# Sixteen VectorE dot products of a four-chunk ring, placed ahead of the first expert routing, with the load that waits for them

**Profile.** How to read it: one execution, slowest core, us unless ns; L and a number is a source line. 1 busy time by engine, 2 the same in 40 slices (tenths; PEclk the granted TensorE clock), 3 DMA queues, 4 the chain that set the end, 5 groups by cost and what they waited for, 6 DMA issues and landing times.

```text
span 1563.5 us, 25569 instructions
## 1 busy us (share of the span) xinstructions
PE 1425.0 (91%) x10080; PEld 1156.9 (74%) x10080; DVE 863.8 (55%) x2331; ACT 492.6 (32%) x1298; POOL 303.9 (19%) x277
## 2 busy tenths in 40 slices
PE   9999999998988888888888799999999999988887
PEld 7888999997888888888878748889755555444444
DVE  6678878878686767777775535722452222211212
ACT  2356323554444444444443411320211111111111
POOL 0000012454444444444455200000000000000000
PEclk9999999999999999999999999999999999999999
DMA  9956969999999999999999977677599999999997
GB/s 369 405 208 263 380 241 421 407 409 421 420 421 419 416 421 420 421 418 415 416 421 421 410 297 309 277 292 305 219 419 426 433 430 426 435 431 428 432 432 297
DMA packets 63828, 596.08 MB, mean 381 GB/s; under 512 B 7152, under 2 KB 8816, under 8 KB 16368
## 3 DMA queue, kind: packets, MB, share of 16 engines
q1 hardware_dynamic: 24416, 317.34, 48.9%
q0 software_dynamic: 39312, 277.37, 42.9%
HBM read 593.63 MB, written 1.05 MB: 380 GB/s over the span
## 4 chain that ended last, share of the span: by engine, by line
PE 59%; DMA 23%; DVE 12%; ACT 3%; issue 2%; POOL 0%; DVEq 0%; SPq 0%; POOLq 0%
PE bank L1120 15%; PE bank L773 12%; DMA weight_slabs<-in_w_moe 12%; DMA weight_slabs<-in_expert_uv,work 9%; PE bank L1329 5%; PE bank L1299 4%; PE bank L1179 3%; PE bank L1006 3%; DVE weight_slabs L2265 2%; PE bank L1358 2%; PE bank L921 2%; DMA gathered_rows<-in_expert_uv,work 2%; PE bank L1059 1%; DVE gathered_rows L2265 1%; PE bank L1345 1%
## 5 line engine op out<-in xcount | busy, mean ns | idle before, releaser
L1120 PE MATMUL bank<-work,gathered_rows 128*128 128x128 f32 x2048 | 260.7, 285 | 45.2 <-ACT work L1639 45.2
L1120 PEld LDWEIGHTS bank<-work,gathered_rows 128*128 128x128 f32 x2048 | 252.8, 200 | 55.8 <-ACT work L1639 52.6
L1120 PE MATMUL bank<-work,weight_slabs 128*128 128x128 f32 x2048 | 256.8, 283 | 36.9 <-ACT work L1639 36.9
L1120 PEld LDWEIGHTS bank<-work,weight_slabs 128*128 128x128 f32 x2048 | 248.7, 198 | 45.4 <-ACT work L1639 43.4
L2265 DVE CUSTOM_DVE_ANT_0 weight_slabs<-weight_slabs,work 128x1024 f32<-128x1024 f32 x128 | 155.4, 1224 | 76.6 <-DMA weight_slabs<-in_expert_uv,work 74.7
L2265 DVE CUSTOM_DVE_ANT_0 gathered_rows<-gathered_rows,work 128x1024 f32<-128x1024 f32 x128 | 155.0, 1223 | 73.6 <-DMA gathered_rows<-in_expert_uv,work 72.9
L1733 POOL DMA_INDIRECT weight_slabs<-in_expert_uv,work x128 | 155.6, 1216 | 176.2 <-PE bank L1120 172.2
L1733 POOL DMA_INDIRECT gathered_rows<-in_expert_uv,work x128 | 138.9, 1085 | 191.9 <-PE bank L1120 162.8
L773 PE MATMUL bank<-hT,weight_slabs 128*128 128x256 f32 x768 | 168.8, 380 | 0.0
L773 PEld LDWEIGHTS bank<-hT,weight_slabs 128*128 128x128 f32 x768 | 145.3, 190 | 21.5 <-issue 2.1
L2532 DVE COPY work<-bank 128x512 f32<-128x512 f32 x32 | 22.1, 691 | 242.9 <-PE bank L1287 242.9
(11 more groups left out here) (419 smaller groups left out, 1787.1 us busy)
## 6 DMA issues: line engine op xcount, KB each, us to landing
weight_slabs<-in_slabs SPq DMA_DIRECT2D x44, 2048.0 KB, 10.2
weight_slabs<-in_w_moe SPq DMA_DIRECT2D x19, 4096.0 KB, 31.1
weight_slabs<-in_w_moe SPq DMA_DIRECT2D x25, 2048.0 KB, 25.4
gathered_rows<-in_w_moe SPq DMA_DIRECT2D x9, 4096.0 KB, 34.5
dots_ring<-in_w_moe SPq DMA_DIRECT2D x10, 2048.0 KB, 32.1
weight_slabs<-in_slabs SPq DMA_DIRECT2D x16, 512.0 KB, 12.3
dots_ring<-in_slabs POOLq DMA_DIRECT2D x16, 512.0 KB, 7.5
gathered_rows<-in_slabs SPq DMA_DIRECT2D x8, 512.0 KB, 13.1
```

What stands on the lines that cost most here:

```text
L1120: ins = nc.tensor.matmul(ps[2 * t + c // 4][:, (c % 4) * P:(c % 4 + 1) * P], row_at[k][:, D + c * P:D + (c + 1) * P], diag[:, k, :], start ...
```

**Starting point.**

| what | value |
|---|---|
| time, median of three | 1563.24 us |
| the profiled execution's own time, and its span | 1565.34 us, 1563.5 us |
| PE busy, DVE busy | 1425.0 us (91%), 863.8 us (55%) |
| DMA | 596.08 MB, mean 381 GB/s |
| GB/s in the stretch from 220 to 360 us, first eight slices of 3.5 us | 9 63 248 323 351 426 435 421 |
| chain of waits from 270 to 460 us, largest shares | PE L1120 41.6%, DMA of rows into slabs 14.3% |

**Computes.**

```python
mod = silu(c_2) @ w_ada_2 + b_ada_2          # second block's modulation; bda0..bda3 are its first 16 columns of 128
# first block, after attention and the recurrent branch:
x  = x + gate1 * (y @ w_out)
h2 = rms_norm(x) * (1 + scale2) + shift2
q  = (h2 @ w_query).reshape(T, 8, 2, 128)    # 8 heads; w_query1 holds heads 2 and 3
s_top, i_top = top_k(einsum('thpd,hpnd->thpn', q, sub_keys), 16)
cand = s_top[:, :, 0, :, None] + s_top[:, :, 1, None, :]
best, pos = top_k(cand, 16)                  # 16 experts for each token and head
act = gelu(einsum('td,thkd->thk', h2, expert_u[idx]))
x  = x + gate2 * einsum('thk,thkd->td', softmax(best) * act, expert_v[idx])
```

**Modification.** The sixteen dots now stand as 3 (in attention), 4, 1, 4, 3 and 1, all with the condition row in `crow2`: a fourth dot before the first `attended_part`, one between the two parts, three in place of two before `residual_tile(0, 1)`, and one before the wait for `sca`. The two groups after the first routing are gone.

```diff
-        def ring_dots(count, row=crow2):
+        def ring_dots(count):
...
-        ring_dots(3)
+        ring_dots(4)
         attended_part("a", 0, 0)
+        ring_dots(1)
         attended_part("a", 0, 1)
...
         residual_tile(0, 0)
         unscaled(0)
-        ring_dots(2)
+        ring_dots(3)
         residual_tile(0, 1)
...
+        ring_dots(1)
         wait_emptied(dve, "sca")
         route(0, 0)
...
         V.nop().then_inc(y_ready, 1)
-        ring_dots(2, crow[:, :])
         gates(0)
         wait_emptied(dve, "ht1")
         for m in range(NPAIR):
             for r in range(TOPK):
-                if m == 0 and r == 1:
-                    ring_dots(2, crow[:, :])
```

More of the change, by code:

```diff
@@ L1815, in ring_dots @@
                 dve.wait_ge(ring_in[j % RING_CHUNKS], 16 * (j // RING_CHUNKS + 1))
-                V.tensor_tensor_reduce(out=w, in0=w, in1=row, scale=1.0, scalar=0.0, op0=ALU.mult, op1=ALU.add,
+                V.tensor_tensor_reduce(out=w, in0=w, in1=crow2, scale=1.0, scalar=0.0, op0=ALU.mult, op1=ALU.add,
                                        accum_out=mod[:, 1, at:at + 1]).then_inc(ring_done, 1)
```

**Predicted.** Bound by a TensorE-VectorE chain up to the first gathered rows, then by TensorE's rows and row transfers, nearly level. Between TensorE 2.1 us later and transfers 1 us gained, 0.9 us slower than 1563.2: 1564.1 us, range 1561.3 to 1567.0.

**After the run.** The edit hardly moved the run time (+0.24%).

The changed kernel takes 1567.41 us, the median of 13 runs from 1564.62 to 1570.31 us; the kernel before takes 1563.75 us in 13 runs beside them (1561.98 to 1566.81). The ratio is 1.0024 with an interval of 1.0016 to 1.0033: 3.7 us slower.

A forecast was written before the change was run, and what follows sets the result against it.

The forecast's parts named there:

- The fourth dot and the last one cost nothing: VectorE: the fourth dot fits its 1.20 us hole before the first attended part, the last the 2.09 us wait for first scores.
- The fifth dot waits for its data: Between the attended parts: chunk issued at 191.0 lands at 197.8, dot ends about 199.3, second part starts 1.6 us late.
- The third dot before the second residual adds 1.2 us: VectorE before the second residual: a third dot adds 1.2 us, since that place already waits 1.6 us for the ring.
- TensorE would come to row 1 later by 2.8 - 0.7 us: TensorE's chain up to row 1, the second gathered row: 2.8 - 0.7 = 2.1 us later.
- The 0.7 us: Before row 1: credit for four dots leaving VectorE, where TensorE stood idle 1.28 us before row 0 and 0.17 before row 1.
- The earlier transfer gives back about 1 us: Query matrix's 2 MB moves from 247.8 to about 228 us; by 237.5 us about 3.9 MB moved against 3.5: 1 us gained.
- "Something between" the two limits: Gathered rows: TensorE 2.1 us later and transfers 1 us gained alternate as limits, so 0.9 us slower overall.
- The prediction's faster case: Fifth chunk lands in time and the row stage follows transfers alone: 1563.2 - 2.7 = 1560.5 us; chance of faster 0.12.

**Why the prediction was wrong.**

The main cause, as the runs show it: the dots were put into VectorE's waits by their length, but two of them stand on the one chain that leads from attention through the second residual to the first gathered row. They delay it by 2.0 and about 1.3 us, 3.49 us with 0.2 us by which a ring chunk comes later still; in the profile TensorE's clock, low behind the longer wait, adds another 1.6 us; 0.7 us comes back where dots were taken away, and the row stage of over 600 us passes the rest on whole: 4.45 us at its start, 4.81 us at a row near 865 us. With the fifth dot alone moved away from between the attended parts the kernel took 1565.05 us, with one dot less before the second residual 1565.14 us, against 1567.41 us for the change and 1563.75 and 1564.14 us for the kernel before in the two series of runs. So the change cost 3.7 us where 0.9 us was forecast: the delay of TensorE was put at 2.1 us in place of 4.45, and part of it was taken to be forgiven, which it was not.

- **The fourth dot and the last one cost nothing: right.** They were to fit VectorE's waits, before the first attended part and before the first scores. The first part starts 3.84 us after TensorE's attended product before and after the change, and the routing behind the last dot is 5.13 us later, no more than TensorE's product behind the query, which stands ahead of it.
- **The fifth dot waits for its data: right, and a little too small.** The prediction said that its chunk, whose load is issued only after the dot four places earlier, would land at about 197.8 us and push the second part by 1.6 us. The trace has 7.41 us for the transfer, a wait of 2.90 us and a push of 2.00 us. With this dot moved to the wait for the first scores, the stretch on TensorE from the attended product to the first output product behind row 1, the second gathered row, fell from 66.13 to 64.06 us (61.68 before the change).
- **The third dot before the second residual adds 1.2 us: right.** The two dots there already waited for the ring, so a third one finds no free time. The first of the three dots came 2.2 us later, the residual 3.5 us, so 1.3 us more.
- **TensorE would come to row 1 later by 2.8 - 0.7 us, 1.6 and 1.2 us for these two dots less what the dots taken away give back: the step that failed most.** The 0.7 us was right in size (5.13 - 4.45), but in place of 2.8 us the delay ahead of it was 5.13: 3.49 us from VectorE, and 1.64 us because TensorE, after 2.32 us without work, ran the squares and the query product largely at the lower clock (a mean of 0.70 from 220 to 222 us and 0.50 to 224), which the sum did not have at all. With nine matmuls of a zero matrix in that wait the clock stayed at 1.00, and the stretch on TensorE from the attended product to the first output product behind row 1 fell from 66.13 to 64.35 us; the median time of 1565.64 us fits that, within the scatter of the runs. That the slow clock cost 1.64 us here is measured; that the wait brought it on is likely and not shown, as the clock held in one of three profiles with such a wait. The Trainium skill, page "TensorE: Matmul & The Clock Gate", Part 1, says that the engine's default is the lower clock and that activity releases it, and that the same kernel can show different numbers of slow matmuls from run to run; the traces fit both, without showing either for one kernel: full speed with the filler, and the clock fell behind waits of 2.32 and 2.26 us but not behind one of 2.34 us, each in a kernel of its own.
- **The earlier transfer gives back about 1 us: wrong.** The prediction had the query matrix move from about 228 us. It was issued at 229.6 us, behind a smaller load that waits for TensorE, and the first gather slid from 228.67 to 232.59 us. By 237.5 us 2.9 MB had moved after the change and 3.5 MB before it (the sums of five slices of 3.5 us). With the load put back to 248.2 us the time was 1567.43 us, against 1567.41: neither gain nor loss from its place is seen.
- **"Something between" the two limits, 0.9 us: wrong.** TensorE's chain sets the pace from the first rows on: it is 4.45 us late at the first output product behind row 1 and 4.81 us late at a row near 865 us. Full transfers from 237 us on were read as a second limit that would forgive part of the delay, and they forgave nothing. The prediction's faster case, 1560.5 us, takes off 2.7 us that it works out from no row; the fifth chunk, on whose landing in time it rests, did not land in time.

**What to carry to other kernels.**

A hole in an engine's timeline fits an instruction only if its data are there when the hole begins: a ring whose next load starts after an earlier dot needs its whole landing time, 7 us here, between the two. Before work is taken from behind a step and put ahead of it, look at which of the two the other engines wait for: VectorE was freed of 4.6 us behind the routing, where TensorE gained 0.7 us, and lost 3.5 us ahead of it, where TensorE came later by all of them. A wait of TensorE that grows, here from 0.83 to 2.32 us, can be followed by a slower clock and so cost more than its length, here 1.64 us in two of three profiles.

**What the runs showed of the hardware.**

A chunk of 512 KB landed 7.41 us after its issue where a load of 2 MB had been issued 1.6 us ahead of it and three more chunks came behind it; the shortest landing of such a chunk in this stretch is 4.1 us. The Trainium skill, page "DMA: Bandwidth & Descriptors", section on queues, rings and completion order, has each DMA engine take turns between the queues that it has work for; this trace fits that, since the queue of the 2 MB load moved 2.23 MB and the queue of the chunks 1.97 MB between 189 and 200 us, and a chunk beside others landed 3.3 us later than the shortest one did, though it does not show the turns themselves.

TensorE's clock, in a kernel that keeps the engine 91% busy, fell from 1.00 to 0.50 behind one idle stretch of 2.3 us, in two of three profiles, and was back at 1.00 some 3 us later (0.94 in the stretch from 224 us). The waits of 1.64 to 1.85 us ahead of the output product, about 20 us earlier, did not lower it in any of the profiles.

The length of a wait does not decide it alone, and such falls are not special to the change. Read in stretches of 2 us, the clock falls 12 to 14 times between 340 and 910 us in every profile, that of the kernel before included, where 13 falls leave it at the lower level for about 54 us in all; the slices of a profile's page, some 39 us each, are too long to show them. In that stage a wait of 1.81 us (before the row at 880.24 us) was followed by 0.50 in the kernel with two dots before the second residual, while a wait of the same length before the same row left the clock at 1.00 in the kernel before and after the change.
